# Prompt attention of a decoder layer: the product with the values runs two chunks behind its transposes, with three banks for transposes and four for scores

## The chip, the core and the metric

The kernel runs on one core of a Trainium2 chip, and the metric is the device time of one execution in microseconds (us). The core has a matrix engine (TensorE, PE in the profile), three engines for the rest (VectorE or DVE, ScalarE or ACT, GpSimd or POOL) and one that issues transfers (SyncE, SP). Each works through its own list of instructions in order and waits for the others on semaphores. TensorE writes only to PSUM, eight banks of 128 x 512 f32; DVE and ACT read these.

## What is computed

One layer of a causal decoder for a prompt of 2048 tokens and 64 newly sampled ones: an input projection, differential attention beside a convolution, an output projection, and a mixture of experts. The change lies in the attention of the prompt: four heads, and for each two softmax maps over 64 features, which are mixed before the product with the values.

```python
def attn_map(qh, kh):
    s = jnp.einsum("bqhd,bkhd->bhqk", qh, kh) * ATTN_SCALE
    return jax.nn.softmax(jnp.where(causal, s, NEG_INF), axis=-1)

a = (attn_map(q[..., :HEAD_DIM], k[..., :HEAD_DIM])
     - lam * attn_map(q[..., HEAD_DIM:], k[..., HEAD_DIM:]))
return jnp.einsum("bhqk,bkhe->bqhe", a, v)
```

## The kernel before

The program is a row of phases with a barrier between them: constants, the mixing weight lambda, the input projection, `prompt_attention`, the attention of the samples, the output projection with the router, the experts, and the last normalization. Nothing of one phase runs beside another.

`prompt_attention` goes through four heads (a loop of two turns, two heads in each). A head has 16 query tiles `qi` of 128 rows. The keys of tile `qi` come in `NCH[qi]` = `qi // 4 + 1` chunks of 512 columns (the last one holds 128 to 512), so tiles 0 to 3 have one chunk, 4 to 7 two, 8 to 11 three and 12 to 15 four. What happens to one tile:

- **Scores** of map `m` (0 or 1), chunk by chunk: two matmuls (L588), on the last chunk a third one that adds the causal mask (L592). A chunk goes to one bank of `ring`, the five banks `scores0` to `scores4` taken in turn; the wait on `exp_done` ahead of a chunk holds PE until the exponential of the chunk that had this bank five chunks ago is done.
- **Maximum**: DVE reduces each chunk (L631), then the parts (L634), and makes the bias of the exponential (L638). No exponential of a map can start before all its chunks are scored and reduced.
- **Exponential**: ACT, one for each chunk, from the bank to `prob` (L681); after it the bank is free.
- **Mix**: when both maps are done, DVE forms the factor from the two row sums (L644 to L649) and adds the maps over the tile's whole width (L655).
- **Transposes**: PE turns a chunk of the mixed map, 128 columns at a time, into a bank of `turn` (L604); there are two banks. ACT copies it to `turned` in SBUF (L691), two buffers.
- **Product with the values**: PE multiplies each turned tile of 128 keys with `v` and adds up in `o_ps` (L616). The product of a chunk waits for the copy (`sb_turned`); a transpose waits until the copy of two chunks ago has emptied its bank. When the last product is done, ACT scales `o_ps` into `out` (L696).

The order of the work is written out by hand. In what follows, **block s** is the step of the loop in which the scores of query tile s are made: its PE list is S0 (scores of map 0 of tile s), P0 (first part of the transposes and products of tile s - 2), S1 (scores of map 1 of tile s), P1 (the rest of tile s - 2). DVE goes through S0's maxima, the mix of tile s - 1, S1's maxima. ACT goes through P0's copies, the exponentials of S0, P1's copies, the scaling into `out`, the exponentials of S1. Blocks 16 and 17 have no scores. T0, T1, ... are the transposes of the tile's chunks and PV0, PV1, ... their products. `cut(qi)` says which of them P0 holds. In P0 and P1 the step c makes Tc and then PV(c - 1): with four chunks, P0 is T0 T1 PV0 T2 PV1 and P1 is T3 PV2 PV3; with three, T0 T1 PV0 and T2 PV1 PV2; with two, T0 T1 PV0 and PV1.

The eight banks are all in use: five for scores, two for transposes, one for `o_ps`.

Of the kernel before, what the change touches and what calls it, by code (L numbers as in the profile page):

```python
# [6 lines left out]
ALU = mybir.AluOpType  # L7
ACT = mybir.ActivationFunctionType
AX = mybir.AxisListType
F32 = mybir.dt.float32  # L10
# [6 lines left out]
P = 128  # L17
# [16 lines left out]
LAMBDA_INIT = 0.2  # L34
# [4 lines left out]
def sems(nc, ctx, *names):  # L39
    return [ctx.enter_context(nc.semaphore(n)) for n in names]  # L40
# [23 lines left out]
def constants(nc, g):  # L64

    with ExitStack() as ctx:
        zeroed, = sems(nc, ctx, "const_zeroed")

        valid_made, = sems(nc, ctx, "valid_made")
        block = ctx.enter_context(nc.Block())  # L70

        @block.gpsimd
        def _(pool):
            nc.gpsimd.memset(g.ident[:], 0.0)
            nc.gpsimd.memset(g.ident_bf[:], 0.0)
            nc.gpsimd.memset(g.causal[:], 0.0).then_inc(zeroed, 1)
            nc.gpsimd.memset(g.valid[:], 1.0).then_inc(valid_made, 1)
            nc.gpsimd.iota(g.iota_e[:], pattern=[[1, 8]], base=0, channel_multiplier=0,
                           allow_small_or_imprecise_dtypes=True)
            pool.wait_ge(zeroed, 1)  # L80
            pool.wait_ge(valid_made, 1)

            nc.gpsimd.affine_select(out=g.valid[:, QT:TT], in_=g.valid[:, QT:TT], compare_op=ALU.is_ge, fill=0.0,
                                    base=TAIL - 1, pattern=[[0, 1]], channel_multiplier=-1)
            for m in (g.ident, g.ident_bf):
                nc.gpsimd.affine_select(out=m[:], in_=m[:], compare_op=ALU.not_equal, fill=1.0, base=0,
                                        pattern=[[-1, P]], channel_multiplier=1)

            nc.gpsimd.affine_select(out=g.causal[:], in_=g.causal[:], compare_op=ALU.is_ge, fill=NEG, base=0,
                                    pattern=[[-1, P]], channel_multiplier=1)  # L90
# [342 lines left out]
def mixing_weight(nc, g):  # L433

    with ExitStack() as ctx:
        vec = ctx.enter_context(nc.sbuf_tensor("lam_vectors", [P, 4, HD], F32))
        prod = ctx.enter_context(nc.sbuf_tensor("lam_products", [P, 2, HD], F32))
        dot = ctx.enter_context(nc.sbuf_tensor("lam_dots", [P, 2], F32))
        ex = ctx.enter_context(nc.sbuf_tensor("lam_exps", [P, 2], F32))
        vectors_in, dot_done, exp_done, made = sems(nc, ctx, "lam_in", "lam_dot", "lam_exp", "lam_made")  # L440
        block = ctx.enter_context(nc.Block())

        @block.sync
        def _(sp):
            for n, v in enumerate((g.lam_q1, g.lam_k1, g.lam_q2, g.lam_k2)):
                sp.dma_start(vec[:, n, :], v.partition_broadcast(P)).then_inc(vectors_in, 16)

        @block.vector
        def _(dve):
            dve.wait_ge(vectors_in, 64)  # L450
            for n in range(2):
                nc.vector.tensor_tensor_reduce(prod[:, n, :], vec[:, 2 * n, :], vec[:, 2 * n + 1, :], 1.0, 0.0,
                                               ALU.mult, ALU.add, dot[:, n:n + 1]).then_inc(dot_done, 1)
            dve.wait_ge(exp_done, 1)
            nc.vector.tensor_scalar(ex[:, 1:2], ex[:, 1:2], -LAMBDA_INIT, None, ALU.add).then_inc(made, 1)
            dve.wait_ge(made, 1)
            nc.vector.tensor_tensor(g.neg_lam[:], ex[:, 1:2], ex[:, 0:1], ALU.subtract).then_inc(made, 1)

        @block.scalar
        def _(act):  # L460
            act.wait_ge(dot_done, 2)
            nc.scalar.activation(ex[:], dot[:], ACT.Exp).then_inc(exp_done, 1)


def prompt_attention(nc, g):


    with ExitStack() as ctx:
        sb = lambda n, s, dt=F32: ctx.enter_context(nc.sbuf_tensor(n, s, dt))
# [5 lines left out]
        prob0 = [sb(f"prob0_{b}", [P, SEQ]) for b in range(3)]  # L475
        prob1 = [sb(f"prob1_{b}", [P, SEQ]) for b in range(2)]
        prob = lambda m, qi: prob1[qi % 2] if m else prob0[qi % 3]
        turned = [sb(f"mix_turned{b}", [P, 512]) for b in range(2)]
        mx = sb("row_max_parts", [P, 3, 2, 4])
        top = sb("row_max", [P, 3, 2])  # L480
        bias = sb("exp_bias", [P, 3, 2])
# [1 line left out]
        total = sb("row_sums", [P, 3, 2])  # L483
        recip = sb("row_recips", [P, 3, 2])
        coef = sb("mix_coef", [P, 3])
        ring = [ctx.enter_context(nc.psum_tensor(f"scores{b}", [P, 512], F32)) for b in range(5)]
        turn = [ctx.enter_context(nc.psum_tensor(f"turn{b}", [P, 512], F32)) for b in range(2)]
        o_ps = ctx.enter_context(nc.psum_tensor("o_ps", [P, 512], F32))
        (in0, in1, scores_ready, part_max, row_max, bias_ready, exp_done, summed, inverted, coef_ready, mixed, ps_turned,
         sb_turned, pv_done, o_kept, out_free, out0, out1, parts0, parts1) = sems(  # L490
# [4 lines left out]
        NCH = [qi // 4 + 1 for qi in range(QT)]  # L495
        before = [sum(NCH[:qi]) for qi in range(QT + 1)]
        GH, SH = before[QT], 2 * before[QT]
        RING, TURNS = len(ring), len(turn)
        width = lambda qi, c: min(512, (qi + 1) * P - c * 512)
# [3 lines left out]
        E_FREE = 1  # L503
        HEAD_DMAS = 12 * 16

        cut = lambda qi: (NCH[qi] + 2) // 2

        def steps():

# [59 lines left out]
        @block.tensor  # L569
        def _(pe):  # L570

            pe.sem_inc(ps_turned, E_FREE)
            pe.sem_inc(pv_done, TURNS)
            with pe.Fori(0, H // 2) as i:
                for u in range(2):
                    pe.wait_ge(head_in[u], 16 * i + 16)
                    pe.wait_ge(parts_in[u], HEAD_DMAS * i + HEAD_DMAS)
                    for what, qi, m in steps():
                        if what == "scores":
                            for c in range(NCH[qi]):  # L580
                                n = chunk_no(qi, m, c)
                                b = ring[(u * SH + n) % RING]

                                pe.wait_ge(exp_done, i * (2 * SH) + (u * SH + n + 1))
                                w = width(qi, c)
                                last = c == NCH[qi] - 1
                                for first, k in ((True, k_high), (False, k_low)):
                                    mm = nc.tensor.matmul(b[:, 0:w], q[u][m][:, qi * P:(qi + 1) * P],  # L588
                                                          k[u][m][:, c * 512:c * 512 + w], start=first,
                                                          stop=not (first or last))  # L590
                                if last:
                                    mm = nc.tensor.matmul(b[:, w - P:w], g.ident_bf[:], g.causal[:],  # L592
                                                          start=False, stop=True)
                                mm.then_inc(scores_ready, 1)
                        elif what == "product":
                            if m == 0:
                                pe.wait_ge(mixed, i * (2 * QT) + (u * QT + qi + 1))
                            for c in (range(cut(qi)), range(cut(qi), NCH[qi] + 1))[m]:
                                if c < NCH[qi]:
                                    n = u * GH + before[qi] + c  # L600

                                    pe.wait_ge(sb_turned, i * (2 * GH) + (n + 1))
                                    for t in range(width(qi, c) // P):
                                        mm = nc.tensor.transpose(  # L604
                                            turn[n % TURNS][:, t * P:(t + 1) * P],
                                            prob(0, qi)[:, c * 512 + t * P:c * 512 + (t + 1) * P], g.ident[:])
                                    mm.then_inc(ps_turned, 1)
                                if c == 0:

                                    pe.wait_ge(o_kept, i * (2 * QT) + (u * QT + qi + 1))  # L610
                                    continue
                                n = u * GH + before[qi] + c - 1
                                pe.wait_ge(sb_turned, i * (2 * GH) + (n + 1 + TURNS))
                                for t in range(width(qi, c - 1) // P):
                                    key = 4 * (c - 1) + t
                                    mm = nc.tensor.matmul(o_ps[:, 0:P], turned[n % TURNS][:, t * P:(t + 1) * P],  # L616
                                                          v[u][:, key, :], start=(key == 0), stop=(key == qi))
                                mm.then_inc(pv_done, 1)
# [1257 lines left out]


PHASES = [constants, mixing_weight, in_projection, prompt_attention, decode_attention, mix_and_route, plan_dispatch, experts, combine]

class Tensors:  # L1880
# [74 lines left out]
```

## Time and profile before

| | us |
|---|---|
| median of 3 runs | 4429.44 (4427.05 to 4431.05) |
| the profiled execution | 4433.12, of which the span of the profile is 4431.4 |
| input projection and what is ahead of it | 0 to 724 |
| prompt attention, four heads | 724.5 to 1161 |
| attention of the samples | 1161 to 1900 |
| the rest | 1900 to 4431.4 |

In a timeline row stand the start, the time that the row takes, the engine, the line, the operation, what it writes and reads, and in brackets how long the engine had been idle and what ended that. A row may sum up several instructions of a kind (x8 at L616 are the products of four tiles of keys, two matmuls each). Matmuls overlap, so that the time from one start to the next tells more than the durations. The heads repeat one pattern: head 0 runs from 724.52 to 832.47 us.

### The profile page before, as it was taken

The numbers are of one execution on the slowest core, as the hardware profiler recorded it, in microseconds if no ns is written. First come the engines' busy times: TensorE is split into PE (matmuls) and PEld (weight loads), VectorE is DVE, ScalarE is ACT, GpSimd is POOL, SyncE is SP. The second block draws the span as 40 slices with busy tenths as digits, with TensorE's granted clock in tenths as the row PEclk, the third lists the DMA queues.
The fourth block names the chain that finished last, engine by engine and source line by source line (L and its number), as shares of the span: only waits on it lengthen the run. The fifth ranks groups of instructions, "written<-read, shape, count | busy, mean of one in ns | idle before, by whom it ended". The sixth has DMA issues, their size and how long they took to land. (4 is left out here: it accounts for less than half of the span.)

```text
span 4431.4 us, 68622 instructions
## 1 busy us (share of the span) xinstructions
PE 3776.0 (85%) x20727; PEld 2491.2 (56%) x20729; DVE 2218.2 (50%) x4207; ACT 1588.4 (36%) x3240; POOL 1240.1 (28%) x1067
## 2 busy tenths in 40 slices
PE   7999994888699888768882879999999999999960
PEld 4444443666566666534441656667666676677640
DVE  1702994777555555445555224544444443434538
ACT  1011113666445444334431224443333433433420
POOL 0012201000133333200001754444444444444430
PEclk9999997999899999988885999999999999999985
DMA  3013427330399999922113239997888977877956
GB/s 112 14 48 132 146 59 163 77 78 11 134 400 403 386 408 372 363 100 66 58 55 125 91 105 267 272 268 173 235 216 230 256 189 161 229 174 186 270 130 215
DMA packets 358935, 817.67 MB, mean 185 GB/s; under 512 B 31720, under 2 KB 211304, under 8 KB 320358
## 3 DMA queue, kind: packets, MB, share of 16 engines
q0 software_dynamic: 125600, 512.88, 38.8%
q1 hardware_dynamic: 233166, 302.54, 21.2%
q8 instruction: 105, 1.72, 0.2%
q14 instruction: 64, 0.52, 0.0%
HBM read 659.59 MB, written 156.10 MB: 184 GB/s over the span
## 5 line engine op out<-in xcount | busy, mean ns | idle before, releaser
L1578 POOL DMA_INDIRECT y_s<-y_rows,scatter_now x322 | 542.1, 1683 | 417.5 <-DVE scatter_now L1747 244.1
L1637 PE MATMUL y_ps<-down_w,hiddenT 128*128 (+1 forms) x1416 | 639.5, 595 | 1.4 <-DVE y_rows L1748 1.4
L1646 PE MATMUL gate_up_ps<-gu_high,x_highT 128*128 128x512 f32 x1416 | 573.2, 405 | 31.9 <-DVE x_lowT L1729 22.1
L200 PE MATMUL p_bank<-xT,wcol 128*128 128x512 f32 (+1 forms) x1600 | 595.3, 532 | 2.7 <-ACT rows L301 1.1
L1648 PE MATMUL gate_up_ps<-gu_high,x_lowT 128*128 128x512 f32 x1416 | 557.2, 394 | 0.0
L1647 PE MATMUL gate_up_ps<-gu_low,x_highT 128*128 128x512 f32 x1416 | 555.6, 392 | 0.0
L200 PEld LDWEIGHTS p_bank<-xT,wcol 128*128 128x128 f32 x1600 | 279.8, 192 | 300.8 <-issue 297.9
L1637 PEld LDWEIGHTS y_ps<-down_w,hiddenT 128*128 128x128 f32 x1416 | 255.9, 191 | 257.9 <-issue 257.7
L1735 DVE TENSOR_TENSOR gu_low<-gu_raw,gu_high 128x1024 fp32r<-128x1024 f32 x260 | 301.1, 1220 | 110.8 <-ACT gu_high L1685 106.2
L1570 POOL DMA_INDIRECT x_rows<-x_s,gather_now x179 | 179.8, 1004 | 584.8 <-DVE gather_now L1723 518.8
L1757 DVE TENSOR_TENSOR hidden<-silu_gate,gate_up_ps 128x256 f32<-128x256 f32 x177 | 74.2, 419 | 515.4 <-ACT silu_gate L1707 515.2
L1646 PEld LDWEIGHTS gate_up_ps<-gu_high,x_highT 128*128 128x128 f32 x1416 | 268.6, 190 | 87.2 <-DVE x_lowT L1729 22.3
L357 DVE SCALAR_TENSOR_TENSOR conv_sum<-glu,conv_taps,conv_sum 128x2048 f32<-128x2048 f32 x240 | 316.2, 1396 | 0.0
L1685 ACT CAST gu_high<-gu_raw 128x1024 fp32r<-128x1024 f32 x260 | 253.4, 1047 | 145.3 <-DMA gu_raw<-in_w_sh_up_dram 62.0
L1648 PEld LDWEIGHTS gate_up_ps<-gu_high,x_lowT 128*128 128x128 f32 x1416 | 268.1, 189 | 58.5
L1647 PEld LDWEIGHTS gate_up_ps<-gu_low,x_highT 128*128 128x128 f32 x1416 | 269.1, 190 | 50.8
L1707 ACT ACTIVATE silu_gate<-gate_up_ps 128x256 f32<-128x256 f32 x177 | 67.8, 383 | 605.3 <-PE gate_up_ps L1648 605.1
L797 PE MATMUL k_ps<-ident,k_lot 128*128 128x128 f32 x2048 | 262.8, 285 | 17.8 <-DMA k_lot<-in_cache_k_dram,cache_rows 17.6
L1139 PE MATMUL proj_ps<-w_o,mixT 128*128 128x512 f32 x544 | 257.1, 634 | 20.9 <-ACT mixT L1168 20.9
L1624 PE MATMUL xr_ps<-ident,x_rows 128*128 128x128 f32 x1424 | 188.0, 275 | 96.7 <-DMA x_rows<-x_s,gather_now 96.6
L797 PEld LDWEIGHTS k_ps<-ident,k_lot 128*128 128x128 f32 x2048 | 235.3, 146 | 53.0 <-issue 49.0
L966 ACT COPY k_turned<-k_ps 128x512 f32<-128x512 f32 x256 | 149.9, 585 | 299.1 <-PE k_ps L797 298.3
(272 smaller groups left out, 5463.9 us busy)
## 6 DMA issues: line engine op xcount, KB each, us to landing
gu_raw<-in_w_gate_dram SPq DMA_DIRECT2D x64, 1024.0 KB, 11.9
gu_raw<-in_w_up_dram SPq DMA_DIRECT2D x64, 1024.0 KB, 15.6
down_w<-in_w_down_dram SPq DMA_DIRECT2D x64, 1024.0 KB, 6.8
wcol<-in_w_in_dram SPq DMA_DIRECT2D x20, 512.0 KB, 3.9
x_s<-x SPq DMA_DIRECT2D x17, 512.0 KB, 2.6
out_dram<-rows POOLq DMA_DIRECT2D x8, 1024.0 KB, 7.8
k_high<-k_high_s POOLq DMA_DIRECT2D x16, 512.0 KB, 23.8
k_low<-k_low_s POOLq DMA_DIRECT2D x16, 512.0 KB, 25.7
```

The lines of the kernel that those rows point to most:

```text
L200: mm = nc.tensor.matmul(bank[c][:, 0:n], wcol[u][:, k, :], xT[:, k, s:s + n], start=(k == 0), stop=(k == KT - 1))
L357: nc.vector.scalar_tensor_tensor(out=acc, in0=src, scalar=taps[:, i, j:j + 1], in1=acc, op0=ALU.mult, op1=ALU.add).then_inc(conv_step, 1)
L797: mm = nc.tensor.transpose(tr[h][:, a * P:(a + 1) * P], klot[l % RING][:, a, h * P:(h + 1) * P], g.ident[:])
L1139: mm = nc.tensor.matmul(p_ps[half][:], mT[:, k, :], wo[:, k, half * 512:(half + 1) * 512], start=(k == 0), stop=(k == KT - 1))
L1578: pool.indirect_dma_start(out=g.y[half], out_offset=bass.IndirectOffsetOnAxis(ap=to[half][:], axis=0), in_=y[half][:], in_offset=None, com ...
L1624: mm = nc.tensor.transpose(x_ps[half][:, k * P:(k + 1) * P], xg[:, kk * P:(kk + 1) * P], g.ident[:])
L1637: mm = nc.tensor.matmul(y_ps[half][:], hT[:, k, :], down[:, w(half, k)], start=(k == 0), stop=(k == F // P - 1))
L1646: nc.tensor.matmul(out, x_high[:, k, :], both(gu_high, k), start=(k == 0), stop=False)
L1647: nc.tensor.matmul(out, x_high[:, k, :], both(gu_low, k), start=False, stop=False)
L1648: mm = nc.tensor.matmul(out, x_low[:, k, :], both(gu_high, k), start=False, stop=(k == KT - 1))
L1685: nc.scalar.copy(gu_high[u][:, at], raw_gu[u][:, at]).then_inc(gu_cast, 1)
L1735: nc.vector.tensor_tensor(gu_low[u][:, at], raw_gu[u][:, at], gu_high[u][:, at], ALU.subtract).then_inc(gu_split, 1)
```

## The change

The product of a chunk now follows two chunks behind its transposes (`BEHIND` = 2), `turn` has three banks and `turned` three buffers, and `ring` has four banks in place of five. `cut(qi)` grows with `BEHIND`. Two semaphores of other phases are folded into existing ones.

```diff
-            nc.gpsimd.memset(g.valid[:], 1.0).then_inc(valid_made, 1)
+            nc.gpsimd.memset(g.valid[:], 1.0).then_inc(zeroed, 1)
...
-            pool.wait_ge(zeroed, 1)
-            pool.wait_ge(valid_made, 1)
+            pool.wait_ge(zeroed, 2)
...
-            nc.vector.tensor_scalar(ex[:, 1:2], ex[:, 1:2], -LAMBDA_INIT, None, ALU.add).then_inc(made, 1)
-            dve.wait_ge(made, 1)
-            nc.vector.tensor_tensor(g.neg_lam[:], ex[:, 1:2], ex[:, 0:1], ALU.subtract).then_inc(made, 1)
+            nc.vector.tensor_scalar(ex[:, 1:2], ex[:, 1:2], -LAMBDA_INIT, None, ALU.add).then_inc(dot_done, 1)
+            dve.wait_ge(dot_done, 3)
+            nc.vector.tensor_tensor(g.neg_lam[:], ex[:, 1:2], ex[:, 0:1], ALU.subtract).then_inc(dot_done, 1)
...
-        turned = [sb(f"mix_turned{b}", [P, 512]) for b in range(2)]
+        turned = [sb(f"mix_turned{b}", [P, 512]) for b in range(3)]
...
-        ring = [ctx.enter_context(nc.psum_tensor(f"scores{b}", [P, 512], F32)) for b in range(5)]
-        turn = [ctx.enter_context(nc.psum_tensor(f"turn{b}", [P, 512], F32)) for b in range(2)]
+        ring = [ctx.enter_context(nc.psum_tensor(f"scores{b}", [P, 512], F32)) for b in range(4)]
+        turn = [ctx.enter_context(nc.psum_tensor(f"turn{b}", [P, 512], F32)) for b in range(3)]
...
-        cut = lambda qi: (NCH[qi] + 2) // 2
+        BEHIND = 2
+        cut = lambda qi: (NCH[qi] + BEHIND + 1) // 2
...
-                            for c in (range(cut(qi)), range(cut(qi), NCH[qi] + 1))[m]:
+                            for c in (range(cut(qi)), range(cut(qi), NCH[qi] + BEHIND))[m]:
...
-                                if c == 0:
+                                if c < BEHIND:
+                                    continue
+                                if c == BEHIND:
 
                                     pe.wait_ge(o_kept, i * (2 * QT) + (u * QT + qi + 1))
-                                    continue
-                                n = u * GH + before[qi] + c - 1
+                                n = u * GH + before[qi] + c - BEHIND
                                 pe.wait_ge(sb_turned, i * (2 * GH) + (n + 1 + TURNS))
-                                for t in range(width(qi, c - 1) // P):
-                                    key = 4 * (c - 1) + t
+                                for t in range(width(qi, c - BEHIND) // P):
+                                    key = 4 * (c - BEHIND) + t
```

What this makes of the two parts: with two chunks, P0 is T0 T1 and P1 is PV0 PV1; with three, T0 T1 T2 PV0 and PV1 PV2; with four, T0 T1 T2 PV0 and T3 PV1 PV2 PV3.

On PE, in block 8 (the products are those of query tile 6, two chunks), from the transposes to the end of the block. First before, then with the change:

```order
L604 MATMUL turn0<-ident,prob0_0 128x128 x4
L604 MATMUL turn1<-ident,prob0_0 128x128 x3
L613 REGISTER_ALU
L616 MATMUL o_ps<-v_head0,mix_turned0 128x128 x4
L584 REGISTER_ALU
L588 MATMUL scores2<-k_high0_1,q_parts0_1 128x512
...
L592 MATMUL scores4<-causal,ident_bf 128x128
L613 REGISTER_ALU
L616 MATMUL o_ps<-v_head0,mix_turned1 128x128 x3
```

```order
L602 MATMUL turn2<-ident,prob0_0 128x128 x4
L602 MATMUL turn0<-ident,prob0_0 128x128 x3
L582 REGISTER_ALU
L586 MATMUL scores3<-k_high0_1,q_parts0_1 128x512
...
L590 MATMUL scores1<-causal,ident_bf 128x128
L612 REGISTER_ALU
L615 MATMUL o_ps<-v_head0,mix_turned2 128x128 x4
L612 REGISTER_ALU
L615 MATMUL o_ps<-v_head0,mix_turned0 128x128 x3
```

The product of the first chunk has moved from ahead of the scores of map 1 to behind them.

On PE, in block 14 (products of query tile 12, four chunks), from the last score of map 0 to the first of map 1. Before, then with the change:

```order
L588 MATMUL scores2<-k_high0_0,q_parts0_0 128x384
L588 MATMUL scores2<-k_low0_0,q_parts0_0 128x384
L592 MATMUL scores2<-causal,ident_bf 128x128
L597 REGISTER_ALU
L604 MATMUL turn0<-ident,prob0_0 128x128 x4
L604 MATMUL turn1<-ident,prob0_0 128x128 x4
L613 REGISTER_ALU
L616 MATMUL o_ps<-v_head0,mix_turned0 128x128 x4
L604 MATMUL turn0<-ident,prob0_0 128x128 x4
L613 REGISTER_ALU
L616 MATMUL o_ps<-v_head0,mix_turned1 128x128 x4
L584 REGISTER_ALU
```

```order
L586 MATMUL scores3<-k_high0_0,q_parts0_0 128x384
L586 MATMUL scores3<-k_low0_0,q_parts0_0 128x384
L590 MATMUL scores3<-causal,ident_bf 128x128
L595 REGISTER_ALU
L602 MATMUL turn0<-ident,prob0_0 128x128 x4
L602 MATMUL turn1<-ident,prob0_0 128x128 x4
L602 MATMUL turn2<-ident,prob0_0 128x128 x4
L612 REGISTER_ALU
L615 MATMUL o_ps<-v_head0,mix_turned0 128x128 x4
L582 REGISTER_ALU
L586 MATMUL scores0<-k_high0_1,q_parts0_1 128x512
```

The third group of transposes has moved ahead of the first product, the second product has left for P1, and map 1's first chunk takes bank `scores0`, the one that map 0's first chunk of the same tile had.

## Rows read from the trace of the kernel before

**Rows 1.** Windows: length; busy PE, PEld, DVE, ACT, POOL; PE clock; DMA share, GB/s. Stage, blocks 6-17.
```profile
724.50:1161.00 436.50, 376.65 (x2400) 296.15 (x2400) 334.52 (x832) 301.05 (x866) 12.43 (x24) 0.96 0.28 57
...
742.36:747.71 5.35, 3.75 (x28) 3.03 (x27) 4.71 (x14) 3.66 (x13) 0.00 (x0) 1.00 1.19 221
747.71:753.15 5.44, 4.33 (x30) 3.36 (x30) 4.95 (x14) 3.80 (x11) 0.00 (x0) 1.00 1.15 213
753.15:758.88 5.73, 5.00 (x38) 4.40 (x37) 5.46 (x14) 4.37 (x13) 0.00 (x0) 1.00 0.31 52
758.88:765.26 6.38, 5.74 (x42) 4.71 (x40) 5.95 (x16) 5.04 (x15) 0.00 (x0) 1.00 0.00 0
765.26:771.98 6.72, 6.23 (x44) 4.98 (x43) 6.18 (x15) 5.46 (x16) 0.00 (x0) 1.00 0.00 0
771.98:779.25 7.27, 6.79 (x47) 5.33 (x46) 6.61 (x15) 5.76 (x16) 0.00 (x0) 1.00 0.01 2
779.25:787.59 8.34, 7.90 (x55) 6.13 (x53) 7.54 (x19) 6.29 (x18) 0.00 (x0) 1.00 0.00 1
787.59:797.10 9.51, 8.61 (x58) 6.47 (x56) 7.57 (x16) 6.85 (x20) 0.00 (x0) 1.00 0.01 3
797.10:807.57 10.47, 9.57 (x60) 6.68 (x59) 8.28 (x16) 7.33 (x21) 0.00 (x0) 1.00 0.00 0
807.57:818.70 11.13, 10.23 (x64) 7.10 (x63) 8.82 (x16) 7.66 (x21) 0.00 (x0) 1.00 0.00 0
818.70:826.68 7.98, 5.47 (x47) 4.99 (x46) 2.90 (x4) 5.07 (x13) 0.00 (x0) 1.00 0.01 2
826.68:832.47 5.79, 5.77 (x51) 5.30 (x49) 0.00 (x0) 2.71 (x5) 0.00 (x0) 1.00 0.01 1
```

**Rows 2.** Waits in the stage (724.5 to 1161 us): total, times, longest.
```profile
PEld scores L588 <- ACT prob L681: 53.4, 100, 1.2
...
PE o_ps L616 <- ACT mix_turned L691: 34.3, 54, 2.5
```

**Rows 3.** Timeline, block 6: a product's wait for the copy, and DVE's mix.
```profile
745.64 1.16 PE L616 MATMUL o_ps<-v_head,mix_turned 128*128 128x128 f32 x8 [1.60 <-ACT mix_turned L691]
...
745.88 1.02 DVE L655 SCALAR_TENSOR_TENSOR prob<-prob,mix_coef,prob 128x768 f32<-128x768 f32 x1
```

**Rows 4.** Timeline, the start of block 9.
```profile
759.17 0.37 ACT L696 ACTIVATE o_head<-o_ps,row_recips 128x128 f32<-128x128 f32 x1 [1.07 <-PE o_ps L616]
...
760.46 0.39 PE L588 MATMUL scores<-k_high,q_parts 128*128 128x256 f32 x1 [0.40 <-ACT prob L681]
```

**Rows 5.** Timeline, block 15: exponentials, the wait for a score bank, transposes, copies, products.
```profile
808.12 0.68 ACT L681 ACTIVATE prob<-scores,exp_bias 128x512 f32<-128x512 f32 x1
...
808.94 0.50 PE L588 MATMUL scores<-k_high,q_parts 128*128 128x512 f32 x1 [0.66 <-ACT prob L681]
...
810.92 1.04 PE L604 MATMUL turn<-ident,prob 128*128 128x128 f32 x8
811.56 1.07 ACT L691 COPY mix_turned<-turn 128x512 f32<-128x512 f32 x2 [0.77 <-PE turn L604]
...
812.20 1.16 PE L616 MATMUL o_ps<-v_head,mix_turned 128*128 128x128 f32 x8 [0.24 <-ACT mix_turned L691]
...
813.20 0.60 PE L604 MATMUL turn<-ident,prob 128*128 128x128 f32 x4
...
813.63 1.06 PE L616 MATMUL o_ps<-v_head,mix_turned 128*128 128x128 f32 x8
...
814.32 0.69 ACT L681 ACTIVATE prob<-scores,exp_bias 128x512 f32<-128x512 f32 x1
814.45 0.47 PE L588 MATMUL scores<-k_high,q_parts 128*128 128x512 f32 x1
```

**Rows 6.** Timeline, block 16: the product behind the last exponentials.
```profile
822.46 1.16 PE L616 MATMUL o_ps<-v_head,mix_turned 128*128 128x128 f32 x8 [2.49 <-ACT mix_turned L691]
```

**Rows 7.** Windows, one microsecond in block 3 of head 0.
```profile
733.00:734.00 1.00, 1.00 (x5) 0.47 (x4) 0.91 (x4) 0.96 (x4) 0.00 (x0) 0.50 1.00 196
```

More of the change, by code:

```diff
@@ L67, in constants @@
         zeroed, = sems(nc, ctx, "const_zeroed")
-        valid_made, = sems(nc, ctx, "valid_made")
         block = ctx.enter_context(nc.Block())
@@ L439, in mixing_weight @@
         ex = ctx.enter_context(nc.sbuf_tensor("lam_exps", [P, 2], F32))
-        vectors_in, dot_done, exp_done, made = sems(nc, ctx, "lam_in", "lam_dot", "lam_exp", "lam_made")
+        vectors_in, dot_done, exp_done = sems(nc, ctx, "lam_in", "lam_dot", "lam_exp")
         block = ctx.enter_context(nc.Block())
```

## The prediction

> **What bounds the kernel now.** I read the windows first, for the share of each engine in the stage and in each block; then the waits, for who holds PE; then the timeline of head 0 block by block, for the order in which the engines release each other. The stage of the change takes 436.5 us of the span's 4431.4; PE is busy for 376.65 of it, DVE for 334.52, ACT for 301.05 [rows 1]. No engine is full, so the stage hangs on chains between three engines. PE's own idle time is 436.5 - 376.65 = 60 us, and two causes stand out: a product that waits for ACT's copy of the turned chunk, 34.3 us in 54 waits, and a weight load for scores that waits for an exponential to free its bank, 53.4 us in 100 waits [rows 2] (part of the latter lies under earlier matmuls). The change goes at the first cause and pays with a bank that the second one lives on.
>
> The blocks differ. In block 6 the product waits 1.60 us [rows 3]; but DVE is busy 4.71 of that block's 5.35 us and 5.46 of block 8's 5.73 [rows 1], so there PE mostly waits while DVE is the bound. From block 12 on DVE has slack (8.82 of 11.13 us in block 15), and the bound is a ring: P1 ends, ACT scales the output and begins S1's exponentials, each exponential frees a bank, PE scores the next tile into it [rows 5].
>
> **The prices**, all from block 15 [rows 5], whose P1 predecessor ended at 807.57 [rows 1]. Call the end of a block E. The exponentials of S1 start at 808.12, E + 0.55. A chunk that waits for the bank of an exponential starts 0.82 behind that exponential's start (808.94 - 808.12). A row of exponentials goes at 0.67 each (three of them between 808.94 and the transposes at 810.92, less the last chunk's own length of 0.64: (810.92 - 0.64 - 808.94) / 2). Four transposes take 0.43 (813.63 - 813.20). The first copy starts 0.64 behind the first transpose, its product 0.64 behind that. A copy holds ACT for about 0.5 (two rows of copies last 1.07). A product of four key tiles takes 0.82 to 1.0 (813.63 to 814.45, 812.20 to 813.20): 0.22 for each key tile.
>
> **What the change takes away.** (a) Blocks 6 and 7: the products move behind S1, so their waits (1.60 in block 6) vanish. S1 of block 6 needs banks that S1 of block 5 gave back by 744.7 in this walk, so PE finishes block 6 at 746.9 in place of 747.71. But DVE is late next: the mix ends at 746.90 (745.88 + 1.02 [rows 3]), and only then can it reduce S1. The gain that reaches DVE is 0.4 us, and with block 7 0.65. (b) Where three transposes run ahead of PV0, its wait of 0.24 in blocks 9 to 15 goes: 12 x 0.108 = 1.3 us of transposes cover the copy's 0.64 + 0.64. (c) In blocks 16 and 17 nothing uses the score ring; T2 is done under the wait of 2.49 [rows 6] or under the output's scaling, which gains 0.4 us in each. That wait itself stays: it is four exponentials long.
>
> **What it adds.** With five banks, a chunk waits for the exponential five chunks back; with four, for the one four back. For tiles of four chunks this is decisive: every chunk of S1 waits for the same chunk of S0, and every chunk of the next S0 for the same of S1. So S0's first chunk, which went out before E + 0.55 for nothing, now starts at E + 1.37 (0.55 + 0.82), where the second one stood. All of S0 is one exponential, 0.67, later. Block 15 in full, against the trace:
> - S0's chunks at E + 1.4, 2.0, 2.7, 3.4; T0 at E + 4.0 (before: 810.92 - 807.57 = 3.35);
> - T0 T1 T2 take 1.3, PV0 runs from 5.3 to 6.3; then PE has nothing, since S1 needs S0's first exponential;
> - ACT copies three chunks from 4.65, and begins S0's exponentials at 6.1 (before 6.75, since T2 came late); S1's chunks start at 6.9, 7.6, 8.3, 8.9, and end at 9.6 (before 9.55);
> - P1 is T3 (two key tiles) with PV1 PV2 PV3, ten key tiles: 0.25 + 2.2. Before it had six: 0.2 + 1.3. The block ends at E + 12.1, against 11.13.
>
> So the 0.65 us that ACT wins is lost again in S1, and the product PV1, which had run while ACT made S0's exponentials, now stands behind S1, where nothing covers it: its 0.9 us is the loss, and the gap of 0.6 us ahead of S1 is what it used to fill. Applied to the kernel before, the same rules give 11.0 for this block, 0.1 short of the trace.
>
> The same walk for all blocks of head 0, as the time by which E comes later than the ends in [rows 1] (block 5 starts the walk at nearly 0):
>
> | block | 6 | 7 | 8 | 9 | 10 | 11 | 12 | 13 | 14 | 15 | 16 | 17 |
> |---|---|---|---|---|---|---|---|---|---|---|---|---|
> | us later | -0.8 | -1.3 | +0.6 | +2.0 | +2.9 | +3.7 | +5.2 | +6.3 | +7.1 | +8.1 | +7.7 | +7.3 |
>
> Blocks 8 and 9 (three chunks of scores, products of two): before, PV0 ran ahead of S1 while DVE was the bound. Now all seven or eight key tiles, 1.5 to 1.8 us, stand between S1 and the scaling of the output, on which ACT's exponentials wait; before, the scaling (759.17 [rows 4]) was early enough. And S0's second chunk waits for the exponential that until now only the third waited for (0.40 in block 9 [rows 4]). Blocks 10 and 11 have the same shape with one bank to spare. Block 12 is the first with four chunks. In blocks 12 and 13 P0 grows by T2 and its copy, so S0's exponentials, and with them every bank of S1, come half a microsecond later than before.
>
> **Edits with no price.** The two folded semaphores remove a wait in the constants and count another one elsewhere: a few instructions in stages that I leave at their times, at most 0.1 us either way. Transfers of the heads wait for `pv_done` of a whole head; a head has more than 100 us to land them. Later phases start behind a barrier and shift as they are.
>
> **A rule against the change.** The granted clock was 0.96 of full in the stage with 60 us of PE idle, and 1.00 in all blocks 6 to 17 [rows 1]; at the start of the head it was 0.50, the 1.2 GHz level [rows 7]. So gaps of up to 2.5 us did not drop it. The Trainium skill, page "TensorE: Matmul & The Clock Gate", section "A second HAM failure mode: psum-queue depth-cycling", says that a kernel that cycles through PSUM banks with frequent short pauses between groups of matmuls can see its clock swing. By that rule the new pauses ahead of S0 and S1 would cost clock as well; the trace, with as many pauses in the same place, has it otherwise.
>
> **Sum.** 7.3 us a head, times four: +29 us. Against the profiled execution, 4433.1 + 29 = 4462; the median of the runs lies 3.7 us under that execution, so 4458.5 is the forecast, 0.66% slower.
>
> **Rivals.**
> - **The copies' waits are real time** (faster). If the 34.3 us of product waits went and the fourth bank were enough, all but the 4 x 2.49 of block 16 would come off: 24 us, 4405. Against it: in blocks 12 to 15 the ring is already waited for with five banks (0.66 in block 15 [rows 5]). A milder form, in which only blocks 6 to 8 and 16, 17 count, gives 4 x (0.65 + 0.8) = 6 us, 4423. Together 0.08.
> - **Only the four-chunk blocks lose** (slower by less). If DVE stays the bound through block 11, the products behind S1 are covered there and +3.7 becomes about -0.6: 7.3 - 4.3 = 3 us a head, 4441. What decides is whether the scaling of the output ends before the bias of S1's exponential is ready; rows of the kernel before show only that it was with PV0 ahead of S1. 0.14.
> - **No effect that can be measured**, gain and loss within 9 us of each other: 0.05.
> - **The clock falls with the pauses.** If another tenth of PE's 377 us ran at half clock, it would add up to 38 us to the forecast: about 4490. 0.04.
> - The forecast itself, with a walk that may be 0.1 to 0.2 us a block off either way (10 blocks, four heads: 4 to 8 us), and half of block 8 to 11's loss in doubt: 4446 to 4468. 0.69.
>
> **Numbers.** About 0.2%, 9 us, is what a measurement of this kernel can tell from no change. Faster by more than that: 0.05 (the strong form of the first rival, and some of its mild form). Within it: 0.08. Slower: 0.87. Range 4438 to 4472: it leaves out the gains, no change and the clock.
>
> **What would show it.** In the changed kernel: heads of 115 us in place of 108; block 15 of 12.1 us; the wait of products for copies down from 34.3 us to the 10 of block 16; waits of scores (PE and its loads) for exponentials well up, with a pause of 0.6 us ahead of S1 in blocks 12 to 15; DVE idle ahead of S1's maxima there; block 6 and 7 shorter. I am wrong if block 9 to 11 keep their length, or if PE is at 0.5 clock anywhere behind block 4.

## The result and the profile after

The kernel with the change takes 4457.65 us (median of 4 runs, 4454.15 to 4460.61) against 4430.24 for the kernel before in the same comparison: 1.0054 times as long, with an interval of 1.0041 to 1.0066, or 18 to 29 us. The forecast was 4458.5. Its single steps are less exact than its total; the section on why the forecast held comes back to that.

The profiled execution has a span of 4458.8 us, 27.4 more than before. From the first score to the start of the last scaling of an output the stage takes 458.5 us in place of 435.9, so 22.6 are its own. All lengths of the stage below are taken this way. The other 4.8 lie in the rest of the program. A second profile of the same program has 458.6 for the stage and 3995.1 for the rest, where the kernel before has 3995.5: so these 4.8 us are taken as scatter.

Windows of the changed kernel (columns as in [rows 1]): the stage; blocks 6, 8, 10, 15 and 16 of head 0; two microseconds of block 16.

```profile
725.04:1183.90 458.86, 383.30 (x2400) 291.41 (x2400) 333.51 (x832) 297.55 (x866) 12.43 (x24) 0.97 0.27 54
742.97:747.43 4.46, 3.75 (x28) 2.95 (x27) 4.22 (x13) 3.44 (x13) 0.00 (x0) 1.00 1.15 214
752.40:760.05 7.65, 5.46 (x38) 4.14 (x37) 6.79 (x18) 4.58 (x14) 0.00 (x0) 1.00 0.40 71
767.80:775.26 7.46, 6.67 (x44) 4.82 (x43) 5.84 (x12) 5.32 (x16) 0.00 (x0) 1.00 0.00 0
814.52:826.47 11.95, 10.33 (x64) 7.24 (x63) 8.38 (x16) 7.56 (x21) 0.00 (x0) 1.00 0.01 1
826.47:835.65 9.18, 6.88 (x47) 6.64 (x46) 2.90 (x4) 4.97 (x13) 0.00 (x0) 0.81 0.00 0
832.00:834.00 2.00, 2.00 (x12) 2.00 (x11) 0.75 (x1) 0.48 (x1) 0.00 (x0) 0.50 0.00 0
```

Against [rows 1], block 6 has lost 0.89 us, block 8 has gained 1.92, block 10 0.74, block 15 0.82. The instructions and their busy times are nearly the same (block 15: PE 10.33 after 10.23, ACT 7.56 after 7.66): what has grown is waiting. Block 16 is longer too, but for a reason of its own: a granted clock of 0.50, the 1.2 GHz level, behind its long pause.

Waits of the changed kernel in the stage (total, times, longest):

```profile
PEld scores L586 <- ACT prob L680: 121.8, 200, 1.7
...
PE scores L586 <- ACT prob L680: 57.5, 75, 1.2
...
PE o_ps L615 <- ACT mix_turned L690: 11.3, 8, 2.3
```

The wait that the change attacks is nearly gone: 34.3 us in 54 waits [rows 2] have become 11.3 in 8. Four of the 8 are the pause of block 16 (2.30 us each, 9.2 in sum), the other four stand in the first blocks of heads 1 and 3 (0.25 to 0.83 us). In its place weight loads for scores wait 121.8 us for an exponential, against 53.4 [rows 2], and the matmuls themselves 57.5 us, against 15.4 in the kernel before:

```profile
PE scores L588 <- ACT prob L681: 15.4, 32, 0.8
```

Timeline, block 15 of head 0 (its predecessor's P1 ended at 814.52), the rows that answer to [rows 5] (E, the end of the block before, is the time at which its last product gives way to the next matmul; PE counts as busy for some 0.2 us more):

```profile
815.06 0.68 ACT L680 ACTIVATE prob<-scores,exp_bias 128x512 f32<-128x512 f32 x1
...
815.89 0.50 PE L586 MATMUL scores<-k_high,q_parts 128*128 128x512 f32 x1 [1.13 <-ACT prob L680]
...
818.42 1.48 PE L602 MATMUL turn<-ident,prob 128*128 128x128 f32 x12
819.06 1.56 ACT L690 COPY mix_turned<-turn 128x512 f32<-128x512 f32 x3 [1.32 <-PE turn L602]
...
819.73 1.12 PE L615 MATMUL o_ps<-v_head,mix_turned 128*128 128x128 f32 x8
...
820.50 0.71 ACT L680 ACTIVATE prob<-scores,exp_bias 128x512 f32<-128x512 f32 x1
...
821.36 0.50 PE L586 MATMUL scores<-k_high,q_parts 128*128 128x512 f32 x1 [0.50 <-ACT prob L680]
...
824.01 0.39 PE L602 MATMUL turn<-ident,prob 128*128 128x128 f32 x2
824.23 2.40 PE L615 MATMUL o_ps<-v_head,mix_turned 128*128 128x128 f32 x20
...
825.12 0.15 DVE L637 TENSOR_SCALAR exp_bias<-row_max 128x1 f32<-128x1 f32 x1
826.47 1.25 PE L602 MATMUL turn<-ident,prob 128*128 128x128 f32 x10
826.67 0.37 ACT L695 ACTIVATE o_head<-o_ps,row_recips 128x128 f32<-128x128 f32 x1 [1.86 <-PE o_ps L615]
826.93 0.68 ACT L680 ACTIVATE prob<-scores,exp_bias 128x512 f32<-128x512 f32 x1
```

Twice in this block PE stands idle for a bank of scores: ahead of S0 (815.89) and ahead of S1 (821.36). PV1, PV2 and PV3 then all run behind S1, and S1's exponentials, whose bias was ready at 825.27 (825.12 + 0.15), start at 826.93, since ACT has the scaling of `out` in its list ahead of them and that waits for the last product. ACT is idle for 1.86 us there. In the blocks before this one each of these exponentials also holds a bank that the next S0 needs. This link, products to scaling to exponentials to banks, is what the experiments take apart.

### The profile page after: what moved, and what is told of

Read it like the earlier page. It is cut to its first block and busy times, and to the rows that moved or that the text cites. A ratio compares the mean times of both kernels' runs of the same rounds, so it can differ in the third digit from the quotient of the medians.

```text
span 4458.8 us, 68573 instructions
## 1 busy us (share of the span) xinstructions
PE 3782.4 (85%) x20727; PEld 2486.5 (56%) x20729; DVE 2216.4 (50%) x4207; ACT 1585.7 (36%) x3240; POOL 1240.6 (28%) x1067
```

## The experiments

The theory: the missing fifth bank makes every S0 wait for the exponentials of S1, and the product that went behind S1 has no cover there; both act through the scaling that stands ahead of the exponentials. The rivals: the loss is in the order alone, whatever the banks; the third bank for transposes gains or loses something by itself; the clock. The runs of one comparison share a chip and its runs of the kernel before (medians 4434.54, 4435.37 and 4435.85 us in the three comparisons). The ratio beside a time is that of its comparison, with a 95% interval; it can differ by 0.001 from the quotient of the two medians. Beside each result stands the length of the stage, 435.9 us in the kernel before and 458.5 in the changed one.

**Four banks and nothing else**, in the kernel before.

```diff
-        ring = [ctx.enter_context(nc.psum_tensor(f"scores{b}", [P, 512], F32)) for b in range(5)]
+        ring = [ctx.enter_context(nc.psum_tensor(f"scores{b}", [P, 512], F32)) for b in range(4)]
```

> The kernel before with four score banks in place of five and nothing else (one PSUM bank stays unused). Theory A, the ring of score banks is the loss: every chunk of a four-chunk tile waits one exponential longer, 0.67 us, both in S0 and in S1, while products and transposes stay where they were. Walked for block 15: T0 at E + 4.0, exponentials of S0 at 7.4, S1's chunks from 8.2, end at E + 12.4 against 11.13. All blocks: 6 to 7 us a head, 4456 us, so as slow as the change or nearly. Theory B, the order is the loss (products that stand behind S1 hold up the scaling of the output and with it the exponentials): the missing bank costs little as long as the products keep their places, about 4432 to 4436.

Measured: 4462.35 us, 1.0072 (1.0059 to 1.0085); stage 465.4 us, 29.5 longer. The loss of the fifth bank alone costs more than the whole change. The weight loads' waits for exponentials rise from 53.4 to 93.5 us, and in block 15 (E at 814.89) the pauses stand where the changed kernel has them:

```profile
PEld scores L588 <- ACT prob L681: 93.5, 168, 1.7
```
```profile
816.26 0.50 PE L588 MATMUL scores<-k_high,q_parts 128*128 128x512 f32 x1 [1.13 <-ACT prob L681]
...
823.02 0.50 PE L588 MATMUL scores<-k_high,q_parts 128*128 128x512 f32 x1 [0.46 <-ACT prob L681]
```

**The order with five banks.** Two banks for transposes as before, three buffers of `turned` (counted apart from the banks, in lines not shown), products two chunks behind; against the changed kernel:

```diff
-        ring = [ctx.enter_context(nc.psum_tensor(f"scores{b}", [P, 512], F32)) for b in range(4)]
-        turn = [ctx.enter_context(nc.psum_tensor(f"turn{b}", [P, 512], F32)) for b in range(3)]
+        ring = [ctx.enter_context(nc.psum_tensor(f"scores{b}", [P, 512], F32)) for b in range(5)]
+        turn = [ctx.enter_context(nc.psum_tensor(f"turn{b}", [P, 512], F32)) for b in range(2)]
```

> The change's order (products two chunks behind, three SBUF buffers for turned chunks) but with five score banks and two banks for transposes, as before; the third group of transposes then waits for the first copy. Theory A: block 15 walks to E + 11.05 against 11.13, blocks 6 and 7 gain 0.4 to 0.6, blocks 8 and 9 lose somewhat because the scaling of the output is late: in sum within 1.5 us a head, 4424 to 4436. Theory B: the loss stays though the fifth bank is back, 4450 or more, with P1 of blocks 8 to 15 ending later and the exponentials of S1 with it.

Measured: 4428.0 us, 0.9991 (0.9981 to 1.0000); stage 432.5, 3.4 shorter than before. With five banks the order does not cost. In head 0 it is 1.55 us ahead at the end of block 7, 0.7 ahead at the end of block 8 and level at the end of block 15: blocks 6 and 7 gain by it, blocks 8, 12 and 13 give the gain back.

**Four banks, a third one for transposes, the old order.** The changed kernel with one line other:

```diff
-        BEHIND = 2
+        BEHIND = 1
```

> Four score banks and three banks and buffers for transposes, in the order of the kernel before (products one chunk behind). The third bank alone: in this order a third group of transposes always stands behind a product that waited for the first copy, so its bank is free anyway. Expected: the stage as long as with four score banks and two for transposes (465 us) within 1 us. If the third bank is worth something by itself, it is shorter than that by several us.

Measured: 4465.21 us (two runs), 1.0068 (1.0048 to 1.0087); stage 465.6, the same as with four score banks alone. In the old order the third bank is worth nothing. Its worth in the new order was not measured by itself.

**The scaling behind the exponentials.** ACT's scaling of `out` is a step of its own, behind S1's exponentials; nothing else moves. In the changed kernel's list of steps:

```diff
                     if qi < QT:
                         yield "scores", qi, m
+                if qi >= 2:
+                    yield "scale", qi - 2, None
```

> The changed kernel, but ACT scales a tile's output behind the exponentials of S1 and not ahead of them. That cuts the link by which a long P1 delays the exponentials and the banks that they free. If the loss goes through that link (my walk: exponentials of S1 start 0.55 us behind the end of P1 though their bias is ready 1.3 to 1.8 us earlier), block 15 shortens from 12.1 to about 10.2 us, a head to 105 to 108, and the kernel ends at 4418 to 4430, no slower than before. If the four banks alone are the bound, whatever ACT's order, it stays within 5 us of 4458.

Measured: 4431.8 us, 0.9993 (0.9984 to 1.0002), 2 us above the expected 4418 to 4430; stage 433.6. Almost the whole loss is back, with four banks and with PV1 to PV3 behind S1. Timeline of block 15:

```profile
818.70 2.40 PE L617 MATMUL o_ps<-v_head,mix_turned 128*128 128x128 f32 x20
...
819.59 0.15 DVE L639 TENSOR_SCALAR exp_bias<-row_max 128x1 f32<-128x1 f32 x1
819.78 0.69 ACT L682 ACTIVATE prob<-scores,exp_bias 128x512 f32<-128x512 f32 x1 [0.51 <-DVE exp_bias L639]
...
820.94 1.47 PE L604 MATMUL turn<-ident,prob 128*128 128x128 f32 x12
...
823.35 1.16 PE L617 MATMUL o_ps<-v_head,mix_turned 128*128 128x128 f32 x8 [0.94 <-ACT mix_turned L692]
```

The exponentials now wait for their bias alone and start 1.16 us before P1 ends (819.78 against 820.94), so a bank is free when S0 wants it. The block takes 10.6 us (from the scores at 810.35 to 820.94) in place of 11.95, as the pause ahead of S0 is gone. The one ahead of S1 stays (0.49 us, to the matmul at 815.83). The same moves the pause of block 16 down from 2.30 to 0.94. What it does not mend is block 8: there S0's third chunk still waits 1.10 us for an exponential of block 7's scores, and S0 of block 9 starts at 35.01 us of the head in both.

**The same step in the kernel before.** Five banks, the old order, the scaling behind the exponentials (the edit just shown, with `BEHIND` = 1, the kernel before's banks, and PE's wait for `o_kept` directly ahead of PV0).

> The order and the banks of the kernel before (products one chunk behind, five score banks, two for transposes), with ACT's scaling of the output behind the exponentials of S1, and PE's wait for that scaling ahead of the first product and not of the second group of transposes. By the walk S1's exponentials start 0.7 us earlier in blocks 12 to 15 (bias at 818.25, exponential at 819.16 in block 15), and S0 of the next block ends 0.8 us earlier: 3 to 3.5 us a head, 4416 us. Blocks 6 to 11 keep their length, since there the bias comes last. If the scaling is not on the path, 4430.

Measured: 4430.47 us, 0.9994 (0.9985 to 1.0003); stage 430.1. The expectation failed. Blocks 13 to 15 do gain, together 1.9 us a head (block 15: 10.6 in place of 11.13), but the blocks up to 9 lose 0.8; over the stage 1.4 us a head are left of the expected 3 to 3.5. In the early blocks ACT has no idle time behind the exponentials; the scaling now stands between them and the copies of the next block. Timeline, early in head 1:

```profile
844.09 0.36 ACT L696 ACTIVATE o_head<-o_ps,row_recips 128x128 f32<-128x128 f32 x1
844.34 0.48 ACT L692 COPY mix_turned<-turn 128x384 f32<-128x384 f32 x1
```

The copy follows the scaling without a gap, 0.25 us later than it could, and the products' waits for copies go up from 34.3 to 41.0 us. Early scaling is a loss where the exponentials wait for it, and a gain where the copies would wait for it.

**PV1 ahead of S1 again.** The changed kernel's banks; for tiles of three and four chunks P0 holds PV0 and PV1 behind T0 T1 T2. In the kernel before only tiles of four chunks (blocks 14 and 15) had PV1 ahead of S1; for three chunks (blocks 10 to 13) this place is new. The line that says how many transposes and products P0 holds, by number of chunks:

```diff
+            turns, pvs = min(cut(qi), NCH[qi]), {1: 0, 2: 0, 3: 2, 4: 2}[NCH[qi]]
```

> The changed kernel with its banks (four for scores, three for transposes), but PV1 goes back ahead of S1 for tiles of three and four chunks: P0 is T0 T1 T2 PV0 PV1, P1 is PV2, or T3 PV2 PV3. If, as predicted, PV1's 0.9 us is lost because it stands behind S1 while PE pauses 0.6 to 0.7 us ahead of S1, block 15 falls from 11.95 to about 11.05 us, blocks 12 to 14 each lose 0.6 to 0.9, blocks 10 and 11 little (there S1's first chunk has its bank at once, and PV1 delays it): 3 to 4 us a head, 4441 to 4447. If the four banks set the pace whatever PE does between, it stays at 4458.

Measured: 4448.94 us, 1.0031 (1.0021 to 1.0041); stage 451.9, 6.6 less than the changed kernel, which had lost clock in one head and this one in three (at 1.64 us each, below): 2.5 us a head without it, under the expected 3 to 4. Timeline of block 15 (E at 811.62):

```profile
816.85 2.02 PE L620 MATMUL o_ps<-v_head,mix_turned 128*128 128x128 f32 x16
...
818.62 0.47 PE L592 MATMUL scores<-k_high,q_parts 128*128 128x512 f32 x1
...
821.12 0.39 PE L608 MATMUL turn<-ident,prob 128*128 128x128 f32 x2
...
822.69 1.47 PE L608 MATMUL turn<-ident,prob 128*128 128x128 f32 x12
```

S0's exponentials run beside the products, S1 starts with no pause, and from S1's end to the block's end it is 1.57 us in place of 2.46 (826.47 - 824.01): the 0.9 us of PV1. Blocks 12 to 15 are 0.4, 0.7, 0.9 and 0.9 us shorter than in the changed kernel; blocks 10 and 11 together are 0.3 longer.

**Each part where it gains.** Five banks, products behind S1 only for the two-chunk tiles of blocks 6 and 7, the scaling behind the exponentials from block 12 on.

```diff
+            if n == 2 and qi < 6:
+                return pvs(0, 2) if m else turns(0, 2)
...
+                    if m and 2 <= qi < LATE:
+                        yield "scale", qi - 2, None
                     if qi < QT:
                         yield "scores", qi, m
-                if qi >= 2:
+                if qi >= LATE:
                     yield "scale", qi - 2, None
```

> Five score banks, two for transposes, and only the parts that gained, each where it gained: the products of tiles 4 and 5 behind S1 (blocks 6 and 7), and the scaling of the output behind the exponentials of S1 from block 12 on; all else in the order of the kernel before. From the block starts of the runs: blocks 6 and 7 gain 0.7 us that the next blocks keep, blocks 12 to 15 about 2.0. 2.5 to 3 us a head, a stage of 424 to 426 us against 435.9, 0.2% on the whole. If the two gains fall on the same slack, or the scaling's 0.27 us turns up ahead of the copies, the stage stays above 430.

Measured: 4422.0 us, 0.9978 (0.9969 to 0.9988); stage 426.5, half a microsecond above the expected 424 to 426. At the end of block 11 a head is 0.8 us ahead of the kernel before, at the end of block 15 2.7, so the two gains add up. All four heads lost clock here (before: two).

**And the pause of block 16.** As the last one, with ACT copying the first two chunks of tile 14 ahead of the exponentials of block 15's S1.

```diff
+                    if qi == QT and m == 0:
+                        yield "copies", qi - 2, range(0, 2)
+                        yield "scores", qi - 1, 1
+                        yield "copies", qi - 2, range(2, 3)
```

> The kernel 'best' with one more edit, at the end of a head: ACT copies the first two turned chunks of tile 14 ahead of the exponentials of S1 of tile 15, not behind them. In block 16 PE waited 2.3 to 2.5 us for that copy, and behind this wait the granted clock was 0.5 for 3.4 us in 4 of 4 heads of 'best', in 2 of 4 before and in none of the four of 'after_late', whose wait was 0.94. Expected: PE waits of at most 1.2 us there (now for the copy of the third chunk and for the last mix), no stretch at 0.5 in any head (1.64 us each), and 0.3 to 0.6 us of path: a stage of 417 to 420 us against 426.5, about 4413. If the clock falls for another reason than this wait, the stretches at 0.5 stay and the stage is 424 or more.

Measured: 4415.78 us, 0.9951 (0.9938 to 0.9963), 20 us faster than the kernel before; stage 420.0. No head lost clock behind block 15. The 0.3 to 0.6 us of path that was expected beside it did not come: the 6.5 us are what four heads' clock costs. Timeline and window of block 16:

```profile
823.65 1.83 PE L637 MATMUL o_ps<-v_head,mix_turned 128*128 128x128 f32 x14 [0.84 <-ACT mix_turned L712]
...
826.21 1.09 PE L625 MATMUL turn<-ident,prob 128*128 128x128 f32 x8 [0.73 <-DVE prob L676]
```
```profile
824.00:832.00 8.00, 7.03 (x61) 6.60 (x60) 2.16 (x1) 2.61 (x5) 0.00 (x0) 1.00 0.00 1
```

**The changed kernel again**, in the last comparison.

> The changed kernel once more, for a second profile. If the 4.8 us by which the rest of the program took longer in its first profile is scatter between executions, the stage is again 457 to 463 us (by the number of heads whose end runs at half clock, 1.64 us each) and the rest lies anywhere in the 3988 to 4005 us that the other profiles show.

Measured: 4457.37 us (two runs), 1.0048 (1.0030 to 1.0065); stage 458.6.

## Why the forecast held, and where its steps did not

**One term of the sum was too large.** The forecast had +7.3 us a head. Time by which the blocks of head 0 end later than before (16 and 17 from head 3, where the clock stayed at 1.00 behind block 15 in both kernels; its block 15 has +7.1):

| block | 6 | 7 | 8 | 9 | 10 | 11 | 12 | 13 | 14 | 15 | 16 | 17 |
|---|---|---|---|---|---|---|---|---|---|---|---|---|
| forecast | -0.8 | -1.3 | +0.6 | +2.0 | +2.9 | +3.7 | +5.2 | +6.3 | +7.1 | +8.1 | +7.7 | +7.3 |
| measured | -0.8 | -1.3 | +0.65 | +2.0 | +2.8 | +3.5 | +4.8 | +5.8 | +6.4 | +7.2 | +6.7 | +6.2 |

The sign and the shape are right in every block. The term that was mis-sized is the cost of blocks 10 to 15: each was put 0.1 to 0.2 us too high, which adds up to 0.9 a head. In block 15 it is +0.82 in place of the forecast's 12.1 - 11.13: S0 starts at E + 1.37 as worked out, but T0 at E + 3.9 in place of 4.0, S1 at 6.84 in place of 6.9 and its end at 9.5 in place of 9.6. Each step of the walk was rounded upward. Four times 6.2 are 24.8 us; 1.6 go back, since one head fewer lost clock in the profiled execution (below), which leaves 23.2. The pause of PE ahead of head 2, whose cause the profile does not show, is 2.2 us in place of 2.8: 22.6, as measured.

**The total came out closer than its terms, by luck.** Of the 27.4 us between the two spans 22.6 are the stage and 4.8 lie outside it, where the repeated profile has none of them. The medians are 27.4 us apart as well, but only one of their executions was profiled, so their difference is not split. By the stage alone the kernel would take 4429.4 + 22.6 = 4452 us, inside the range and 6.5 below the forecast; the last comparison, with 4457.37 - 4435.85 = 21.5 us, has that size.

**(a) Blocks 6 and 7**: right, -0.8 and -0.5 us. What the walk did not see is whose gain it was. From the start of block 6 to the start of block 9 the kernel before takes 16.52 us, the new order with five banks 15.82, four banks alone 17.03 and the changed kernel 17.08. With four banks the moved products gain nothing by the end of block 8.

**(b), (c) The waits of products**: right. The forecast left the 10 us of block 16; 9.2 are measured there and 2.1 in the first blocks of two heads, and blocks 16 and 17 end 0.4 and 0.5 earlier where it said 0.4 each.

**The ring**: shown. Four banks alone lengthen the stage by 29.5 us, of which 1.6 are one more head that lost clock, so 28 or 7.0 a head. The kernel with PV1 ahead of S1 is 16.0 longer than before, 14.4 without its clock or 3.6 a head, so its order, with the third bank for transposes, gives back 3.4. The products of two-chunk tiles behind S1 have no part in that: at the end of block 11 of head 0 this kernel is 3.8 us later than the kernel before, and four banks alone are 2.7 later. It catches up in blocks 12 and 13, where T2 and PV1 now stand ahead of S1 (0.9 us), and in 14 and 15, where T2 stands ahead of PV0 (2.6 us), to 4.6 against 7.0 at the end of block 15; blocks 16 and 17 bring the other 1.0. The changed kernel has PV1 behind S1 and is 2.5 a head longer again (458.5 - 451.9, plus 3.3 for two heads of clock, over four). These are differences along one row of runs and so add up to the 6.1 a head of the change; what they show is the size of each.

**"Its 0.9 us is the loss"**: this was said of block 15, and the kernel with PV1 hoisted shows it to 0.1 us. As the reason for the whole loss it would have been wrong. In blocks 14 and 15, the only ones in which the change took PV1 from ahead of S1, it makes 1.8 of the 6.1 us a head. The rest of the 2.5 is what the hoisted kernel gains in blocks 12 and 13, where the kernel before had PV1 behind S1 too, less the 0.3 that it loses in 10 and 11.

**What I had as a detail is the lever.** The forecast names the output's scaling ahead of the exponentials in the walk of blocks 8 and 9 and counts it in the 0.55. Moving it one place down on ACT takes back 24.8 us, more than the change cost (1.6 of it is clock, and 1.35 a head lies in blocks 16 and 17, behind the score ring). So much of the shortness of four banks comes from exponentials that are held up by a product they have nothing to do with. Not all of it: in block 8, where S0's third chunk still waits 1.1 us for its bank, next to nothing is gained, and the pause ahead of S1 stays in block 15. With the scaling moved in both, four banks reach the end of block 15 of head 0 3.4 us later than five banks in the old order do. How much of that is the bank and how much the order was not separated.

**The rivals.** "The copies' waits are real time": 23 us of these waits went and the stage got longer; with five banks the same order gains 3.4, of which 1.6 are clock. "Only the four-chunk blocks lose": blocks 9 to 11 add 2.9 us (forecast 3.1). What was to decide it was whether the scaling ends before the bias is ready. At the end of block 8 of the changed kernel it does not; the bias stands at 759.68, the scaling starts at 760.34:

```profile
759.53 0.15 DVE L637 TENSOR_SCALAR exp_bias<-row_max 128x1 f32<-128x1 f32 x1
...
760.34 0.37 ACT L695 ACTIVATE o_head<-o_ps,row_recips 128x128 f32<-128x128 f32 x1 [1.87 <-PE o_ps L615]
```

"The clock falls with the pauses": the new pauses of 0.5 to 1.3 us left the granted clock at 1.00 in blocks 6 to 15 of all four heads, in both profiles. But the sentence "gaps of up to 2.5 us did not drop it" was wrong. It was read from head 0 alone; in heads 1 and 2 of the same kernel the clock fell behind that gap. And the forecast's own sign of being wrong, "at 0.5 clock anywhere behind block 4", did occur, in block 16 of head 0 of the changed kernel. It shows nothing about the new pauses, since block 16 falls so in the kernel before too. (The price of this rival, 38 us on top of 4458.5, should also have read about 4497, not 4490.)

## What the chip showed beside this

Two windows of the kernel before, each behind the same pause of 2.49 us at the same place of the program. The first is in head 0, the second in head 1:

```profile
823.00:825.00 2.00, 2.00 (x20) 2.00 (x19) 1.97 (x1) 0.58 (x1) 0.00 (x0) 1.00 0.00 0
930.00:932.00 2.00, 2.00 (x12) 2.00 (x11) 1.63 (x1) 0.58 (x1) 0.00 (x0) 0.53 0.01 4
```

PE is busy all the time in both, but gets through 20 matmuls in the one and 12 in the other. The pause itself:

```profile
929.13 1.21 PE L616 MATMUL o_ps<-v_head,mix_turned 128*128 128x128 f32 x8 [2.49 <-ACT mix_turned L691]
```

In some heads the clock falls to the 1.2 GHz level behind this pause and in some it does not. Where it falls, its stretch at 0.50 lasts 3.4 us, and the head ends 1.64 us later (from the last scores to the next head 17.62 against 15.98). Stretches at 0.50 in the first blocks of heads, such as [rows 7], occur in every kernel and are not counted here. Heads that fell, out of four in each profile: before 2, changed 1 and 1 in its two profiles, four banks alone 3, with the third bank for transposes 3, PV1 hoisted 3, order with five banks 1, scaling late in the kernel before 2, each part where it gains 4. The pause of block 16 was 2.3 to 2.7 us in all these: 20 of 36 heads. In the two kernels where it was 0.94, or 0.84 and later 0.73, no head of eight fell. The last kernel gained 6.5 us of stage over the one before it, and 4 x 1.64 is 6.6: this is the size of the clock alone. What decides between heads with the same pause stays open.

The Trainium skill, page "TensorE: Matmul & The Clock Gate", section "A second HAM failure mode: psum-queue depth-cycling", connects a swinging clock with frequent short pauses between groups of matmuls. The traces here do not bear it out: the frequent pauses of 0.5 to 1.3 us left the clock at 1.00, and it fell behind the single long one, in 20 of 36 heads.

## What to carry to other kernels

A wait counts only through what it holds up; before giving a buffer away, count how many of them the next stage has in flight when the resource that empties them is late, and walk one block from the rows (here that gave the cost of every block to 0.2 us). Before buying a buffer, look in the in-order list of the engine that empties it for a step that waits for something unrelated: moving one such step took back 24.8 us of the stage, where the missing bank alone had cost 29.5. Then move it only in the blocks where that engine has idle time, and read the clock in every repetition of the pattern, not in the first.
